# Tokens of the first expert block: formed by one-hot matrix products from SBUF, where they were gathered from DRAM

## The chip, the cores and the metric

The kernel runs on one core of a Trainium2 chip. The metric is device time in microseconds (us); the runs of the kernel before gave a median of 1525.57 us (three runs, 1522.67 to 1530.29).

## The reference

Two transformer blocks run over 512 tokens of width 1024. The first has windowed attention, a pooling branch and an MLP. The second has a mixer of retention and gated recurrences, and then a mixture of 32 experts, of which each token uses two. Only that last part matters here:

```python
e_in_group = jnp.einsum('nge,ng->ne', e_logits, jax.nn.one_hot(g_idx, N_GROUPS, dtype=jnp.float32))
top_val, top_idx = lax.top_k(e_in_group, TOP_K_INNER)
...
for e in range(N_EXPERTS):
    hid = jax.nn.silu(tok @ w_gate[e]) * (tok @ w_up[e])
    out = out + combine[:, e:e + 1] * (hid @ w_down[e])
```

## The kernel before

The kernel is written for each engine as a list of instructions with semaphores; what stands first in an engine's list runs first, and a wait holds up all that is behind it on that engine. Tokens lie on the 128 partitions in four chunks `c`. Everything up to the router is dense work on TensorE with weights that stream in on SyncE's DMA queue (SP).

The expert stage goes expert by expert, in blocks of 64 tokens (block b is expert b; 31 "static" blocks, then a loop at run time for the rest and for experts with more than 64 tokens). An expert's weights are 3 MB, in three parts of 1 MB (gate, up, down). Seven slots (`RING`) hold them: blocks 0 to 6 are loaded ahead, and block b+7 is loaded into the slot of block b when its gate and up products are done (`unit_done`, parts 0 and 1) and when its down product is done (`m_down`, part 2). All of these loads stand in SP's list, in order.

The normed rows of the tokens, `H2` (four chunks of 128 tokens by 1024), are made by ScalarE in a part of the slots of blocks 4 and 5 that is still free (`EXPF[:, 16384:20480]`), and written to the DRAM tensor `h2`. So part 2 of block 4 and part 0 of block 5 can only be loaded when `H2` is no longer needed: SP waits for the write to DRAM (`hd_out`).

The routing turns the logits into one-hots on VectorE (DVE): `OH[:, x, e]` says that choice x = (c, k) of a token is expert e, `SLOT` is the token's place in its expert, and `JHOT[:, x, j]` is the one-hot of that place. Small products on TensorE turn these into lists of row indices (L2011, into `IDXG` by L1296) and into weights (L2016, into `WS` by L1300). GpSimd then gathers a block's 64 rows from `h2` by an indirect DMA into `XG` (three buffers); a row is fetched in two halves of 512, so `XG` is 128 x 512. TensorE transposes it (`x_tr`, four transposes, L2030, into PSUM bank 2 or 3), DVE applies scale and shift (`x_copy`, L1352 and L1354, into `XT`), and TensorE does gate and up (`gate_up`, L2042), the transpose of the hidden row (L2049) and down (`down`, L2060). DVE weighs the result (L1369) and GpSimd scatters it to DRAM. TensorE's order is `x_tr(0)`, then for each b: `gate_up(b)`, `x_tr(b+1)`, `down(b-1)`, `h_tr(b)`.

Lines in what follows are those of the kernel before unless said otherwise; the changed kernel has other line numbers for the same instructions (L2030 is L2044 there, L2042 is L2056, L2016 is L2030).

Of the kernel before, what the change touches and what calls it, by code (L numbers as in the profile page):

```python
# [17 lines left out]
ALU = mybir.AluOpType  # L18
AX = mybir.AxisListType

P = 128
S = 512
D = 1024
NC = S // P
KD = D // P
# [20 lines left out]
BLOCK = 64  # L46
# [24 lines left out]
def build(nc, t):  # L71

    ctx = ExitStack()
    with ctx:
# [3 lines left out]
        def sem(name):  # L78
            return ctx.enter_context(nc.semaphore(name))
# [26 lines left out]
        PS = ctx.enter_context(nc.psum_tensor("ps", [P, 8, 512], F32))  # L106

        def ar(off, n, rows=P):
            return AR[0:rows, off:off + n]
# [68 lines left out]
        IDXG, IDXS = ar(13080, 52).bitcast(U32), ar(13132, 52).bitcast(U32)  # L178
# [11 lines left out]
        H2 = EXPF[:, 16384:20480].rearrange("p (c n) -> p c n", c=NC)  # L190
        XTR = EXPF[:, 20480:22528].rearrange("p (b k n) -> p b k n", b=2, k=KD)

        JHOT, BHOT = ar(18432, 512).rearrange("p (x j) -> p x j", x=8), ar(18944, 512).rearrange("p (x a e) -> p x a e", x=8, a=2)
# [13 lines left out]
        OH = ar(19984, 256).rearrange("p (x e) -> p x e", x=8)  # L207
# [7 lines left out]
        BONE = ar(19720, 160).rearrange("p (x b) -> p x b", x=8)  # L215
        SLOTS = [ar(0, E_UNIT), ar(E_UNIT, E_UNIT)] + [EXP[:, x, :] for x in range(RING - 2)]
        XG = ar(14336, 1536).rearrange("p (b n) -> p b n", b=3)
        XT = ar(15872, 1024).rearrange("p (b n) -> p b n", b=2)
        YB = ar(16896, 1024).rearrange("p (b n) -> p b n", b=2)
        SGM, HR = ar(17920, 128), ar(18048, 128)  # L220
# [182 lines left out]
        xr_tr, xr_a, xr_d, h2_d = [sem(x) for x in ("router_x_transposed", "router_x_first", "router_x_last", "h2_scaled")]  # L403
        rt_arg, rt_exp = sem("route_arg"), sem("route_exp")
        route_mm, jb_d, route_d, idx_d = [sem("route_" + x) for x in ("mm", "onehots", "experts", "idx")]
        hd_out, xg_in = sem("h2_out"), [sem(f"x_in{x}") for x in range(3)]
        xt_tr, xt_cp, ht_tr, ht_cp = sem("x_transposed"), sem("x_copied"), sem("h_transposed"), sem("h_copied")
# [4 lines left out]
        dn_in = [sem(f"down_in{x}") for x in range(RING - 2)] + ada_in  # L412
        gu_base, dn_base = [0] * (RING - 2) + [16 * (M0 // 2)] * 2, [0] * (RING - 2) + [16 * 12] * 2
        xg_zero, ws_cp = sem("x_zeroed"), sem("weight_copied")
        over_free, over_x, over_y = sem("overflow_slot_free"), sem("overflow_x_in"), sem("overflow_y_out")
        y_out, yc_in = [sem("y_out0"), sem("y_out1")], [sem(f"yc_in{c}") for c in range(NC)]
        fin_x, fin_d = sem("final_x"), sem("final_done")
# [42 lines left out]
        def _(sp):  # L460
# [67 lines left out]
            def expert_part(b, part, signal):  # L528
                w = slice(UNIT * part, UNIT * part + UNIT)
                sp.dma_start(SLOTS[b][:, w], t["w_exp"][b, :, w]).then_inc(signal[b], 16)  # L530
# [25 lines left out]
            sp.wait_ge(logits, NC)  # L556
            expert_part(5, 1, gu_in)
            sp.wait_ge(hd_out, 16 * NC)
            expert_part(4, 2, dn_in)
            expert_part(5, 0, gu_in)  # L560
            for b in range(RING, STATIC):
# [3 lines left out]
            with sp.Fori(0, n) as j:  # L565
                e = sp.value_load(EBI[0:1, bass.ds(j, 1)], min_val=0, max_val=N_EXP - 1)
                sp.wait_ge(over_free, j + 1)
                for part in range(3):
                    w = slice(UNIT * part, UNIT * part + UNIT)
# [298 lines left out]
        def _(dve):  # L868
            link = Link(dve, dve_link)
# [27 lines left out]
            for n, (g, q, hh) in enumerate(heads):  # L897
# [3 lines left out]
                b = 0  # L901
                hd = 2 * q + hh
                if g == 0:
# [5 lines left out]
                    w = 256  # L909
                else:  # L910
# [3 lines left out]
                    w = P  # L914
# [176 lines left out]
            for n in range(J0 + 3, J0 + 6):  # L1091
                j = n - J0 - 3
# [24 lines left out]
            for h in range(6):  # L1117
                b = 3 * (h % 2)
# [164 lines left out]
            link(dve.tensor_reduce(SLOT, SLX, AX.X, ALU.add))  # L1283
            dve.tensor_tensor(JHOT, IOTA.unsqueeze(1).broadcast_to([P, 8, BLOCK]), SLOT.unsqueeze(2).broadcast_to([P, 8, BLOCK]), ALU.is_equal).then_inc(jb_d, 1)

            dve.wait_ge(rt_exp, 1)
            link(dve.tensor_reduce(RS[:, 13, :], RS[:, 4:8, :].rearrange("p g c -> p c g"), AX.X, ALU.add))
            dve.wait_ge(rt_exp, 2)
# [135 lines left out]
        def _(pool):  # L1424
            link = Link(pool, pool_link)
# [129 lines left out]
            def gather(b, buf, index, signal):  # L1555
                pool.indirect_dma_start(XG[:, buf, :], None, halves_of_h2, bass.IndirectOffsetOnAxis(ap=index, axis=0),
                                        bounds_check=2 * S - 1, oob_is_err=False).then_inc(signal, 16)
# [5 lines left out]
            for b in range(N_EXP):  # L1563
                if b >= 3:
                    pool.wait_ge(xt_tr, b - 2)
                gather(b, b % 3, IDXG[:, b:b + 1], xg_in[b % 3])
                if b == 4:
                    pool.wait_ge(idx_d, 2)
                if b >= 4:
                    pool.wait_ge(y_cp, b - 3)  # L1570
                    scatter(b % 2, IDXS[:, b - 4:b - 3], y_out[b % 2])
# [20 lines left out]
        def _(pe):  # L1592
            pe.wait_ge(const_in, 16 * NCONST)
            norm_pe(pe, 0)
            for n in range(A0, V0):
# [3 lines left out]
                for m in range(2):  # L1599
                    last = feature(pe, n % 2, m, P, 256, U, 2 * (n % 2) + m, norm=0 if n == A0 and m == 0 else None)  # L1600
# [3 lines left out]
            for c in range(NC):  # L1604
                for k in range(KD):
                    tok = slice(P * c, P * c + P)
                    last = three(pe, PS[:, 2 + c // 2, 256 * (c % 2):256 * (c % 2) + 256], (UH[:, k, tok], UL[:, k, tok]),
                                 wpair(V0 % 2, 256 * k, 256), k == 0, k == KD - 1)
            last.then_inc(unit_done, 1)
            with pe.Fori(0, NU_B // 2) as i:  # L1610
                for s in range(2):
                    unit_is_in(pe, 2 * i + B0 + s)
                    pe.wait_ge(z_out, 2 * i + B0 + s - 1)
                    for m in range(2):
                        last = feature(pe, s, m, P, 256, U, 2 * s + m)
                    last.then_inc(unit_done, 1)
            for n in range(C0, D0):
                unit_is_in(pe, n)
                for c in range(NC):
                    for k in range(4):  # L1620
                        kk = 4 * (n - C0) + k
                        last = three(pe, PS[:, 4 + c, :], (UH[:, kk, c:S:4], UL[:, kk, c:S:4]), wpair(n % 2, 512 * k, 512), kk == 0, kk == KD - 1)
# [4 lines left out]
            for pair in range(2):  # L1627
                block_n = 7 * pair
                for m, ks in enumerate(MIX_BLOCKS):
                    bank = 3 * pair + m  # L1630
                    pe.wait_ge(z_out, C0 if bank < 4 else D0)
                    for k in ks:
                        last = three(pe, PS[:, bank, :], wpair(D0 % 2, P * block_n, P), (VH[:, 3 * pair + k, :], VL[:, 3 * pair + k, :]), k == ks[0], k == ks[-1])
# [36 lines left out]
            for n, (g, q, hh) in enumerate(heads):  # L1670
# [3 lines left out]
                b = 0  # L1674
# [3 lines left out]
                for c in range(NC):  # L1678
                    if g == 0:
                        o, k0, kn = (P, 0, P) if c == 0 else (0, P * (c - 1), 2 * P)  # L1680
                        out = PS[:, b + c // 2, 256 * (c % 2) + o:256 * (c % 2) + o + kn]
                        last = pe.matmul(out, qt[:, P * c:P * c + P], kt[:, k0:k0 + kn], start=True, stop=True)
                    else:
                        last = pe.matmul(PS[:, b, P * c:P * c + P], qt[:, P * c:P * c + P], kt[:, P * c:P * c + P], start=True, stop=True)
# [9 lines left out]
            for c in range(NC):  # L1694
                last = pe.transpose(PS[0:48, 0, P * c:P * c + P], ST[:, c, :], IDN[:, :])
# [4 lines left out]
            for c in range(NC):  # L1700
                last = pe.transpose(PS[:, 1, 48 * c:48 * c + 48], RW[:, P * c:P * c + P], IDN[0:48, 0:48])
# [4 lines left out]
            for c in range(NC):  # L1706
                last = pe.transpose(PS[0:12, 2, P * c:P * c + P], WT[:, c, :, :].rearrange("p g h -> p (g h)"), IDN[:, :])
# [29 lines left out]
            for m in range(8):  # L1737
                if m in (2, 6):
                    pe.wait_ge(t1_d, 4 if m == 2 else 3)
                last = feature(pe, n % 2, m, P, D, AT, (2, 0, 4, 6)[m // 2] + m % 2, P, 2)  # L1740
# [29 lines left out]
            for k in range(16):  # L1770
                last = pe.matmul(PS[:, 0, k:k + 1], ACC[:, P * k:P * k + P], COLS[:, 59:60], start=True, stop=True)
# [7 lines left out]
            for n in range(H0, J0 + 6):  # L1779
# [11 lines left out]
                if n < I0:  # L1791
                    h, kh = (n - H0) // 2, (n - H0) % 2
                    for c in range(NC):
                        for k in range(4):
# [4 lines left out]
                            last = three(pe, PS[:, 4 * h + c, :], (UH[:, kk, tok], UL[:, kk, tok]), wpair(n % 2, 512 * k, 512), kk == 0, kk == KD - 1)  # L1799
                else:  # L1800
                    for m in range(2):
                        last = feature(pe, n % 2, m, P, 256, U, 2 * (n % 2) + m)
# [12 lines left out]
            for m in range(2):  # L1815
                last = feature(pe, 0, m, P, 256, U, m)
# [46 lines left out]
            for h in range(7):  # L1863
                if h < 6:
                    b, r0 = 3 * (h % 2), 64 * (h % 2)
# [51 lines left out]
            for p in range(5):  # L1917
                q_, k_ = gated(p)[:2]
                both = slice(rows_of(p, 0).start, rows_of(p, 1).stop)
                for lev in range(-1, 9):  # L1920
                    if lev < 0:
                        for hh in range(2):
                            r = rows_of(p, hh)
                            bank_free(p, hh)
                            for c in range(NC):
                                last = pe.matmul(PS[:, hh, P * c:P * c + P], k_[r, P * c:P * c + P], q_[r, P * c:P * c + P], start=True, stop=True)
# [8 lines left out]
                    if lev < 7:  # L1935
                        for c in range(NC):
                            queries = right[:, :, P * c:P * c + P].rearrange("p h (n two m) -> p h n two m", two=2, m=1 << lev)[:, :, :, 1, :]
                            last = pe.matmul(PS[:, bank, :].rearrange("p (h c t) -> p h c t", h=2, c=NC)[:, :, c, :], left[:, P * c:P * c + P], queries,  # L1938
                                             start=True, stop=True)
                    elif lev == 7:  # L1940
                        pe.matmul(PS[:, bank, 0:256], left[:, 0:P], right[:, :, P:2 * P], start=True, stop=True)
                        last = pe.matmul(PS[:, bank, 256:512], left[:, 2 * P:3 * P], right[:, :, 3 * P:S], start=True, stop=True)
                    else:
                        pe.matmul(PS[:, 4, :], left[:, 0:P], right[:, :, 256:S], start=True, stop=True).then_inc(lvl_s, 1)
                        bank_free(p, 11)
                        last = pe.matmul(PS[:, 5, :], left[:, P:2 * P], right[:, :, 256:S], start=True, stop=True)
# [62 lines left out]
            for x in range(8):  # L2009
                for g in range(2):  # L2010
                    last = pe.matmul(PS[BLOCK * g:BLOCK * g + BLOCK, 0, 0:64], JHOT[:, x, :], BHOT[:, x, :, :], start=x == 0, stop=x == 7)  # L2011
            last.then_inc(route_mm, 1)
            pe.wait_ge(jb_d, 4)
            for x in range(8):
                for g in range(2):
# [10 lines left out]
            def x_tr(b, buf, x, landed, count):  # L2026

                pe.wait_ge(landed, count)
                for c in range(4):
                    last = pe.transpose(PS[:, 2 + x, P * c:P * c + P], XG[:, buf, P * c:P * c + P], IDN[:, :])  # L2030
                    if isinstance(b, int) and (b, c) == (STATIC - RING + 3, 0):
                        last.then_inc(over_free, 1)
                last.then_inc(xt_tr, 1)
# [30 lines left out]
            def loads(b):  # L2064
                return b // RING + 1
# [1 line left out]
            def down_static(b):  # L2067
                down(b, b % RING, b % 2, dn_base[b % RING] + 16 * loads(b))

            x_tr(0, 0, 0, xg_in[0], 16)  # L2070
            for b in range(STATIC):
                gate_up(b, b % RING, b % 2, b % 2, gu_base[b % RING] + 32 * loads(b))
                x_tr(b + 1, (b + 1) % 3, (b + 1) % 2, xg_in[(b + 1) % 3], 16 * ((b + 1) // 3 + 1))
                if b:
                    down_static(b - 1)
                h_tr(b, b + 1)
                if b == 8:
                    over_index()
# [5 lines left out]
            with pe.Fori(0, n) as j:  # L2084
                b = j + STATIC
# [201 lines left out]
```

## Time and profile before

| | |
|---|---|
| median of the runs | 1525.57 us |
| the profiled execution | 1524.17 us |
| its span (first to last instruction) | 1522.3 us |
| TensorE matmul busy | 1376.1 us, 90% of the span |
| DVE busy | 713.2 us, 47% |
| ScalarE busy | 391.7 us, 26% |
| GpSimd busy | 298.3 us, 20% |
| mean granted TensorE clock | 0.933 of full speed |
| bytes moved by DMA | 249.11 MB, of which 228.73 MB on the queue that SP feeds |

Busy shares are a mean over stages with different limits, and say little about one stage. What a change in the expert stage is worth has to be read there: which engine waits, for what, and whether the DMA engines run without a break.

### The profile page before, as it was taken

What the parts mean: (1) busy time and instruction counts of PE and PEld (TensorE: products, weight loads), DVE (VectorE), ACT (ScalarE), POOL (GpSimd) and SP (SyncE); (2) the same over time, 40 slices, a digit from 0 to 9 for tenths busy, and PEclk for the clock granted to TensorE, in tenths of its full rate; (3) what the DMA queues carried; (4) which work ended last, traced back from release to release, by engine and by line L of the source; (5) the groups of instructions that cost most, each with busy time, mean ns of one, the idle gap of its engine ahead of it and who ended that gap; (6) DMA issues with size and microseconds to landing.
All of it is one profiled execution on the core that took longest, in us unless ns stands there. A gap on an engine that the chain in (4) does not pass through costs nothing.

```text
span 1522.3 us, 17400 instructions
## 1 busy us (share of the span) xinstructions
PE 1376.1 (90%) x6971; PEld 1053.4 (69%) x6971; DVE 713.2 (47%) x937; ACT 391.7 (26%) x503; POOL 298.3 (20%) x280
## 2 busy tenths in 40 slices
PE   5999999999899999999979999977888959997872
PEld 4889888777788888888758887665666835554430
DVE  3324432365564554647461323287882436443234
ACT  5222544432432322223342222311112210000001
POOL 0500000001120201102000008045551113332212
PEclk9999999999999999999889999877877969999996
DMA  5222322534153453535022231000003979999964
GB/s 199 90 104 97 122 93 84 201 110 166 42 225 149 166 207 124 206 125 196 31 108 72 99 103 70 28 22 1 1 1 107 406 308 379 415 417 419 417 264 173
DMA packets 44261, 249.11 MB, mean 164 GB/s; under 512 B 10101, under 2 KB 10757, under 8 KB 17441
## 3 DMA queue, kind: packets, MB, share of 16 engines
q1 hardware_dynamic: 36514, 228.73, 39.2%
q0 software_dynamic: 7104, 17.35, 3.0%
q10 hardware_dynamic: 576, 2.10, 0.3%
q8 instruction: 47, 0.77, 0.2%
q14 instruction: 20, 0.16, 0.0%
HBM read 240.26 MB, written 17.06 MB: 169 GB/s over the span
## 4 chain that ended last, share of the span: by engine, by line
PE 75%; DMA 8%; DVE 6%; issue 3%; ACT 3%; SPq 2%; POOL 2%; POOLq 0%; ACTq 0%; DVEq 0%
PE ps L334 19%; PE ps L336 19%; PE ps L335 19%; DMA experts<-in_w_exp 6%; PE ps L2042 4%; PE ps L2060 2%; SPq L523 1%; PE ps L1938 1%; PE ps L1856 1%; PE ps L1666 1%; PE ps L288 1%; DVE raw L1157 1%; DMA arena<-h,arena 1%; DMA h<-experts 1%; DVE arena L1157 1%
## 5 line engine op out<-in xcount | busy, mean ns | idle before, releaser
L319 DVE TENSOR_TENSOR w_low<-raw,w_high 128x2048 fp32r<-128x2048 f32 x81 | 214.4, 2648 | 268.7 <-ACT w_high L315 268.7
L334 PE MATMUL ps<-u_high,w_high 128*128 128x512 f32 (+1 forms) x712 | 279.5, 392 | 0.0
L336 PE MATMUL ps<-u_high,w_low 128*128 128x512 f32 (+1 forms) x712 | 277.3, 389 | 0.0
L335 PE MATMUL ps<-u_low,w_high 128*128 128x512 f32 (+1 forms) x712 | 277.1, 389 | 0.0
L315 ACT ACTIVATE w_high<-raw 128x2048 fp32r<-128x2048 f32 x81 | 154.6, 1910 | 184.0 <-PE ps L336 153.3
L334 PEld LDWEIGHTS ps<-u_high,w_high 128*128 128x128 f32 (+1 forms) x712 | 132.9, 187 | 30.4 <-issue 1.7
L336 PEld LDWEIGHTS ps<-u_high,w_low 128*128 128x128 f32 (+1 forms) x712 | 132.9, 187 | 29.0
L335 PEld LDWEIGHTS ps<-u_low,w_high 128*128 128x128 f32 (+1 forms) x712 | 133.0, 187 | 28.2 <-issue 0.2
L334 PE MATMUL ps<-w_high,v_high 128*128 128x512 f32 x320 | 125.4, 392 | 0.0
L336 PE MATMUL ps<-w_high,v_low 128*128 128x512 f32 x320 | 125.2, 391 | 0.0
L335 PE MATMUL ps<-w_low,v_high 128*128 128x512 f32 x320 | 125.1, 391 | 0.0
L1479 POOL TENSOR_TENSOR v_low<-arena,v_high 128x1024 fp32r<-128x1024 f32 x16 | 54.1, 3383 | 265.7 <-ACT v_high L712 265.7
L2042 PE MATMUL ps<-experts,arena 128*64 128x256 f32 x736 | 88.4, 395 | 12.3 <-DMA experts<-in_w_exp 12.3
L2042 PEld LDWEIGHTS ps<-experts,arena 128*64 128x64 f32 x736 | 56.0, 142 | 38.4 <-issue 13.5
L334 PE MATMUL ps<-w_high,u_high 128*128 128x512 f32 (+1 forms) x192 | 72.9, 380 | 9.4 <-ACT w_high L315 7.6
L855 ACT ACTIVATE arena<-ps 128x128 f32<-128x128 f32 x33 | 9.2, 278 | 254.6 <-PE ps L2042 199.8
L336 PE MATMUL ps<-w_high,u_low 128*128 128x512 f32 (+1 forms) x192 | 72.6, 378 | 0.0
L335 PE MATMUL ps<-w_low,u_high 128*128 128x512 f32 (+1 forms) x192 | 72.5, 378 | 0.0
L334 PEld LDWEIGHTS ps<-w_high,v_high 128*128 128x128 f32 x320 | 60.5, 189 | 12.7 <-issue 0.2
L336 PEld LDWEIGHTS ps<-w_high,v_low 128*128 128x128 f32 x320 | 60.4, 189 | 12.7
L335 PEld LDWEIGHTS ps<-w_low,v_high 128*128 128x128 f32 x320 | 60.5, 189 | 12.4
L1359 DVE TENSOR_TENSOR arena<-arena,ps 128x128 f32<-128x128 f32 x31 | 8.9, 288 | 119.8 <-ACT arena L855 83.4
(393 smaller groups left out, 1979.5 us busy)
## 6 DMA issues: line engine op xcount, KB each, us to landing
raw<-in_w SPq DMA_DIRECT2D x82, 1024.0 KB
experts<-in_w_exp SPq DMA_DIRECT2D x69, 1024.0 KB
arena<-in_w_exp SPq DMA_DIRECT2D x30, 1024.0 KB
arena<-in_w_ada SPq DMA_DIRECT2D x24, 1024.0 KB
gates<-arena POOLq DMA_DIRECT2D x16, 256.0 KB, 3.0
arena<-gates POOLq DMA_DIRECT2D x2, 2048.0 KB, 9.2
arena<-y SPq DMA_DIRECT2D x8, 512.0 KB, 6.8
x<-in_x SPq DMA_DIRECT2D x1, 2048.0 KB, 7.3
```

The lines of the kernel that those rows point to most:

```text
L288: last = pe.transpose(PS[:, b, c * P:(c + 1) * P], XN[:, c, k * P:(k + 1) * P], IDN[:, :])
L315: act.activation(WH[:, 1 - s, :], RAW[:, 1 - s, :], ACT.Copy).then_inc(hi_ready, 1)
L319: dve.tensor_tensor(WL[:, 1 - s, :], RAW[:, 1 - s, :], WH[:, 1 - s, :].bitcast(F32), ALU.subtract).then_inc(lo_ready, 1)
L334: pe.matmul(out, a[0], b[0], start=start, stop=False)
L335: pe.matmul(out, a[0], b[1], start=False, stop=False)
L336: return pe.matmul(out, a[1], b[0], start=False, stop=stop)
L523: sp.dma_start(SLOTS[slot][:, w], e[:, w]).then_inc(gu_in[slot], 16)
L1157: dve.copy_predicated(dst, own, src).then_inc(lvl_a, 1)
L1479: pool.tensor_tensor(VL[:, 2 * s:2 * s + 2, :], SQ[:, s % 2, :, :], VH[:, 2 * s:2 * s + 2, :].bitcast(F32), ALU.subtract).then_inc(hid_lo, 1)
L1666: last = pe.matmul(PS[r0:r0 + 64, 4 + (n // 2) % 2, P * c:P * c + P], VT[:, kc, 64 * hd:64 * hd + 64], PTB[:, n % 2, x, :], start=(b == 0 ...
L2042: last = pe.matmul(PS[BLOCK * g:BLOCK * g + BLOCK, bank, 0:256], XT[:, x, P * c + BLOCK * h:P * c + BLOCK * h + BLOCK], SLOTS[slot][:, HAL ...
L2060: last = pe.matmul(PS[BLOCK * g:BLOCK * g + BLOCK, 5 + x, :], HT[:, x, BLOCK * k:BLOCK * k + BLOCK], SLOTS[slot][:, w:w + HALF], start=k = ...
```

## The change

The first block's tokens are no longer gathered. DVE makes a selection matrix `SEL` (token by place, for expert 0) from `JHOT` and the expert-0 column of `OH`: a product of 128 x 512 and a sum of its two halves, 128 x 256. TensorE multiplies `H2` by it: for each of 8 slices of 128 features, four accumulating products (one for each chunk of tokens) with a slice of `H2` (128 x 128) as the loaded weights and a chunk of `SEL` (128 x 64) as the moving side. The result is what `x_tr(0)` left in PSUM bank 2, and it signals `xt_tr` as `x_tr(0)` did. GpSimd's gathers and TensorE's transposes begin with block 1. SP waits for `xt_tr` too before it overwrites `H2`.

```diff
+        SEL8, SEL = ar(16896, 512).rearrange("p (c k j) -> p c k j", c=NC, k=2), ar(17408, 256).rearrange("p (c j) -> p c j", c=NC)
...
             sp.wait_ge(hd_out, 16 * NC)
+            sp.wait_ge(xt_tr, 1)
             expert_part(4, 2, dn_in)
             expert_part(5, 0, gu_in)
...
+            dve.wait_ge(jb_d, 3)
+            link(dve.tensor_tensor(SEL8, JHOT.rearrange("p (c k) j -> p c k j", k=2), OH[:, :, 0:1].rearrange("p (c k) e -> p c k e", k=2).broadcast_to([P, NC, 2, BLOCK]), ALU.mult))
+            dve.tensor_tensor(SEL, SEL8[:, :, 0, :], SEL8[:, :, 1, :], ALU.add).then_inc(sel_d, 1)
             dve.wait_ge(rt_exp, 1)
...
-                gather(b, b % 3, IDXG[:, b:b + 1], xg_in[b % 3])
+                if b:
+                    gather(b, b % 3, IDXG[:, b:b + 1], xg_in[b % 3])
...
             last.then_inc(route_mm, 1)
+            pe.wait_ge(sel_d, 1)
+            pe.wait_ge(h2_d, NC)
+            for k in range(KD):
+                w = P * (k % 4) + BLOCK * (k // 4)
+                for c in range(NC):
+                    last = pe.matmul(PS[:, 2, w:w + BLOCK], H2[:, c, P * k:P * k + P], SEL[:, c, :], start=c == 0, stop=c == NC - 1)
+            last.then_inc(xt_tr, 1)
             pe.wait_ge(jb_d, 4)
...
-            x_tr(0, 0, 0, xg_in[0], 16)
             for b in range(STATIC):
                 gate_up(b, b % RING, b % 2, b % 2, gu_base[b % RING] + 32 * loads(b))
-                x_tr(b + 1, (b + 1) % 3, (b + 1) % 2, xg_in[(b + 1) % 3], 16 * ((b + 1) // 3 + 1))
+                x_tr(b + 1, (b + 1) % 3, (b + 1) % 2, xg_in[(b + 1) % 3], 16 * ((b + 1) // 3 + ((b + 1) % 3 > 0)))
```

TensorE's order from the end of the routing to block 1, before (a row is a line, the operation, what it writes and reads, its shape; the semaphores in brackets are those it waits for):

```order
L2004 MATMUL ps<-arena 128x32
L2011 MATMUL ps<-arena 64x64 [waits route_onehots]
L2011 MATMUL ps<-arena 64x64 x15
L2016 MATMUL ps<-arena 64x32 [waits route_onehots]
L2016 MATMUL ps<-arena 64x32 x15
L2030 MATMUL ps<-ident,arena 128x128 [waits x_in0]
L2030 MATMUL ps<-ident,arena 128x128 x3
L2042 MATMUL ps<-arena 64x256 [waits gate_up_in0,x_copied]
L2042 MATMUL ps<-arena 64x256 x15
L2030 MATMUL ps<-ident,arena 128x128 [waits x_in1]
```

The same place in the changed kernel (its L2018 is the old L2011, its L2030 the old L2016, its L2056 the old L2042, its L2044 the old L2030; `first_tokens` is the semaphore of `SEL`, `h2_scaled` that of `H2`):

```order
L2011 MATMUL ps<-arena 128x32
L2018 MATMUL ps<-arena 64x64 [waits route_onehots]
L2018 MATMUL ps<-arena 64x64 x15
L2025 MATMUL ps<-arena,experts 128x64 [waits h2_scaled,first_tokens]
L2025 MATMUL ps<-arena,experts 128x64 x31
L2030 MATMUL ps<-arena 64x32 [waits route_onehots]
L2030 MATMUL ps<-arena 64x32 x15
L2056 MATMUL ps<-arena 64x256 [waits gate_up_in0,x_copied]
L2056 MATMUL ps<-arena 64x256 x15
L2044 MATMUL ps<-ident,arena 128x128 [waits x_in1]
```

Four transposes are gone from TensorE's list, and 32 products stand ahead of the 16 that make the block weights. On DVE the changed kernel has this between the one-hots and the first `x_copy` (L1302 is the old L1296, L1306 the old L1300, L1358 and L1360 the old L1352 and L1354):

```order
L1287 TENSOR_TENSOR arena<-arena 128x512 [waits dve_link]
L1290 TENSOR_TENSOR arena<-arena 128x512 [waits route_onehots]
L1291 TENSOR_TENSOR arena<-arena 128x256 [waits dve_link]
L1293 TENSOR_REDUCE arena<-arena 128x4 [waits route_exp]
...
L1302 TENSOR_SCALAR arena<-ps,cols 128x32 [waits route_mm]
L1303 TENSOR_SCALAR arena<-ps,cols 128x32
L1304 COPY arena<-ps 128x160
L1306 COPY arena<-ps 128x32 [waits route_mm]
L1358 TENSOR_TENSOR arena<-ps,mod_cols 128x512 [waits x_transposed,dve_link]
L1360 TENSOR_TENSOR arena<-arena,mod_cols 128x512 [waits x_copied]
```

L1290 and L1291 are new there; all else keeps its order. The copy of the block weights (L1306) still stands ahead of the first `x_copy`, and it waits for the products that now come behind the 32 new ones.

## Rows read from the trace of the kernel before

**Rows 1.** Chain that ended last: start us, duration us, engine or DMA, line.

```profile
1221.50 11.18 DMA h<-experts
1233.55 7.10 DMA arena<-h,arena
1240.70 1.13 PE ps L2030 x4
1243.39 6.40 PE ps L2042 x32
...
1252.12 3.67 PE ps L2042 x32
...
1342.78 31.67 DMA experts<-in_w_exp
```

**Rows 2.** Windows of the expert stage: length, busy us, granted clock, DMA share, GB/s.

```profile
1184.00:1232.00 48.00, 40.94 (x269) 35.94 (x269) 24.13 (x86) 16.63 (x22) 5.78 (x10) 0.89 1.01 422
...
1236.00:1240.00 4.00, 0.00 (x0) 0.00 (x0) 0.00 (x0) 0.00 (x0) 1.08 (x2) 0.50 0.99 405
...
1241.00:1250.60 9.60, 7.77 (x40) 4.25 (x38) 1.82 (x4) 0.28 (x1) 1.00 (x1) 0.59 0.08 26
1250.60:1256.00 5.40, 4.21 (x36) 2.63 (x37) 1.63 (x4) 0.16 (x1) 1.00 (x1) 1.00 0.97 356
1256.00:1259.30 3.30, 3.30 (x21) 1.39 (x21) 2.81 (x6) 0.12 (x1) 0.00 (x0) 1.00 0.30 78
...
1261.00:1458.00 197.00, 181.08 (x1272) 97.55 (x1267) 86.13 (x199) 7.78 (x28) 55.27 (x54) 0.97 1.01 416
```

**Rows 3.** Timeline, SP's own: weight loads of blocks 7 and 8.

```profile
1249.81 0.80 SPq L523 DMA_DIRECT2D arena<-in_w_exp  x2
1258.29 0.33 SPq L526 DMA_DIRECT2D arena<-in_w_exp  x1
...
1264.61 0.33 SPq L526 DMA_DIRECT2D arena<-in_w_exp  x1
```

**Rows 4.** Timeline from the routing to block 0: start us, us, engine, line.

```profile
1225.54 1.88 PEld L2004 LDWEIGHTS ps<-arena 128*128 128x128 f32 x8
...
1227.59 0.42 DVE L1281 TENSOR_TENSOR arena<-arena,ps 128x256 f32<-128x256 f32 x1 [1.94 <-PE ps L2004]
...
1228.51 0.69 DVE L1284 TENSOR_TENSOR arena<-arena 128x512 f32<-128x512 f32 x1
...
1230.91 1.83 PEld L2016 LDWEIGHTS ps<-arena 128*64 128x64 f32 x32
1231.27 0.25 DVE L1296 TENSOR_SCALAR arena<-ps,cols 128x32 uint32<-128x32 f32 x1 [0.71 <-PE ps L2011]
...
1232.69 0.80 SPq L530 DMA_DIRECT2D experts<-in_w_exp  x2
1232.92 0.19 DVE L1300 COPY arena<-ps 128x32 f32<-128x32 f32 x1 [1.02 <-PE ps L2016]
...
1241.92 0.69 DVE L1352 TENSOR_TENSOR arena<-ps,mod_cols 128x512 f32<-128x512 f32 x1 [8.81 <-PE ps L2030]
```

**Rows 5.** Windows of TensorE: L288 (two), L1771, then L1776, then the routing.

```profile
394.30:398.90 4.60, 4.60 (x22) 4.60 (x23) 2.46 (x4) 2.82 (x5) 0.00 (x0) 0.50 0.02 4
399.00:400.00 1.00, 1.00 (x12) 1.00 (x11) 0.89 (x2) 1.00 (x2) 0.00 (x0) 1.00 0.00 0
...
750.60:755.00 4.40, 4.40 (x22) 4.40 (x21) 0.00 (x0) 0.00 (x0) 1.03 (x2) 0.50 0.00 0
755.00:760.50 5.50, 5.50 (x8) 0.88 (x9) 5.31 (x7) 3.61 (x7) 0.00 (x0) 0.50 0.00 0
...
1229.20:1233.00 3.80, 3.63 (x64) 3.49 (x64) 1.90 (x10) 0.00 (x0) 0.00 (x0) 0.50 1.04 434
```

**Rows 6.** Timeline: streams of 128-column loads, at full clock and at half.

```profile
1206.61 1.87 PEld L1982 LDWEIGHTS ps<-arena,experts 128*128 128x128 f32 x16
...
749.27 5.76 PEld L1771 LDWEIGHTS ps<-cols,arena 128*128 128x128 f32 x32 [1.26 <-issue]
```

More of the change, by code:

```diff
@@ L414, in build @@
         xg_zero, ws_cp = sem("x_zeroed"), sem("weight_copied")
+        sel_d = sem("first_tokens")
         over_free, over_x, over_y = sem("overflow_slot_free"), sem("overflow_x_in"), sem("overflow_y_out")
```

## The prediction

> **What bounds the kernel now.** I read the chain of waits first. At the seam between routing and experts it is a chain of copies: the rows of `H2` go to DRAM (from 1221.50, 11.18 us), come back by the gather (7.10 us), are transposed (1.13 us), and `gate_up(0)` starts at 1243.39 [rows 1]. So TensorE stands still for want of tokens that were in SBUF all along, and that is where the change acts.
>
> What such a saving is worth depends on the rest of the stage, so I next looked at the DMA engines by windows. They run at a share of 1.01 and 422 GB/s up to 1232, and still at 0.99 from 1236 to 1240 [rows 2]: the seven slots are being filled. Then they fall to 0.08 from 1241 to 1250.6, recover for 5.4 us, drop to 0.30 up to 1259.3, and from 1261 to 1458 run at 1.01 without a break [rows 2]. The chain agrees: late in the stage it consists of waits for weights, such as the 31.67 us from 1342.78 [rows 1]. So the stage ends when the weights are in. Its bytes are fixed; what can move the end is the time in which the DMA engines stand still ahead of 1261. The two holes have a cause each. In the first, all slots are full and SP can load nothing until `gate_up(0)` is done: its next loads (block 7, parts 0 and 1) go out at 1249.81. In the second it waits for `down(0)` to free part 2, at 1258.29 [rows 3]. Both follow the end of `gate_up(0)`. **The question is therefore one number: how much earlier or later `gate_up(0)` ends.** The end of the kernel moves by as much.
>
> **The change, part by part.**
>
> *The new DVE work.* The 128 x 512 product costs what L1284 costs, 0.69 us, the 128 x 256 sum what L1281 costs, 0.42 us, with links of about 0.04 us [rows 4]. The one-hots end at 1229.20 (1228.51 + 0.69), so `SEL` is ready at about 1230.4. TensorE's loads for L2011 are through at 1230.91, when those of L2016 begin [rows 4]: `SEL` is in time, and the new products start at about 1230.9. The indices (L1296, at 1231.27) come some 0.6 us later than before. That is hidden: the gather waits for `h2` and starts at 1233.55 [rows 1], and SP saw that write done at 1232.69 [rows 4]. Without that cover it would cost the 0.6 us.
>
> *The new products.* 32 products in f32, each with a 128 x 128 piece of `H2` as weights. In the trace one f32 product shows as two records, each with a load of its own: L2004's four products have eight loads [rows 4]. So there are 64 loads of 128 columns. The clock there is 0.50, the lower level of 1.2 GHz: it was so from 1229.2 to 1233 [rows 5]. The nearest row is L2004: same type, same 128 x 128 weights, moving sides of 32 to 128 columns around our 64, half clock: 8 loads in 1.88 us, 0.235 us each [rows 4], so 15.0 us for 64. From below at this clock: L288 and L1771, 22 records in 4.60 us and in 4.40 us, 0.20 to 0.21 us each [rows 5], so 13 us. From below at any clock: L1982 at full clock, 16 loads in 1.87 us, 0.117 us each [rows 6], so 7.5 us. I take the half clock and 0.222 us, between the first two, as L2004's eight include the start of the first: **14.2 us**, ending at 1245.1.
>
> The row of L2004 can be held against a rule: the Trainium skill (TensorE: Matmul & The Clock Gate, section LDWEIGHTS) makes a load's time the number of its columns over 1.2, in ns, whatever the rows. For 128 columns that is 107 ns, and by it the 64 loads would take an estimated 6.8 us and `gate_up(0)` would end earlier than before. The f32 loads of this trace take about twice that, so I go by the trace.
>
> *What stands behind them on TensorE.* L2016, which makes the block weights, now comes after. Its loads take 1.83 us at half clock [rows 4]; with the last stream 1.9 us, to 1247.0. On DVE the copy of these weights (L1300) stands ahead of `x_copy(0)`, so `x_copy(0)` waits for L2016, not only for the new products. In the kernel before this cost nothing, as the copy was done at 1233.1, long before L1352 at 1241.92 [rows 4]. Now it is on the path: 1247.0 + 0.3 for the copy and its link = 1247.3.
>
> *From there* `x_copy(0)` takes what it took, 1.47 us (1241.92 to 1243.39) [rows 4, 1]: `gate_up(0)` starts at 1248.8, against 1243.39, **5.4 us later**. With its old 6.40 us [rows 1] it ends 5.4 us later; block 1's 3.67 us [rows 1] is the same work at full clock, so a rise of the clock earlier in it could give back up to 1.5 us or so. I count none.
>
> *What is removed.* The gather of block 0 and four transposes: they were the path before, 18.3 us of write and gather and then 1.13 us [rows 1], and are replaced by the above. Gathers 1 and 2 start 1.4 us earlier, needlessly: they are wanted after `gate_up(0)`. Gather 3 waits for `xt_tr`, as before, and goes out some 3 us later; it is wanted two blocks of 6.3 us [rows 3] after `gate_up(0)` and takes about 7 us, so it stays hidden.
>
> *The new wait on SP.* Behind it stand 2 MB (block 4 part 2, block 5 part 0) and then all later loads. They went out at 1232.69 [rows 4]; now at 1245.1. The DMA engines finish their backlog at about 1236 (the end near 1240.9, less 2 MB at 422 GB/s, 5.0 us) and then stand idle till 1245. The 2 MB arrive by about 1251, before the loads of block 7 can start (1255), so this wait adds nothing to the delay of `gate_up(0)`. Blocks 4 and 5 want them 25 us later, at 6.3 us a block [rows 3]. If `gate_up(0)` were early, this would eat at the gain: the 2 MB would then meet block 7's loads.
>
> *The sum.* +14.2 (products), +1.9 and 0.3 (weights and their copy), +1.47 (`x_copy`), all from 1230.9, less the old start 1243.39: +5.4 us. The profiled execution of 1524.17 us would be 1529.6; the runs' median is 1.40 us above it, so **1531.0 us** beside 1525.57. Bounds within this case: 13 us of products and the earlier rise, +2.7; 15.0 us, +6.2.
>
> **The rivals.**
>
> *A: the clock rises on the way.* L288's transposes, also 128-column loads, ran at 0.50 from 394.3 to 398.9 and the clock was at 1.00 from 399 [rows 5], while they still went on. If it does so here, 4.7 us after the start: 21 loads at 0.222 us, 43 at 0.117 in 5.0 us, end at 1240.6; L2016 at full clock about 1.0, copy 0.3, `x_copy` 1.47: start at 1243.4, but `gate_up(0)` in 3.67 us: end at 1247.1 against 1249.8. That is -2.7 us, **1522.9 us**. By the Trainium skill (same page, section What you observe) sustained matmuls bring the clock to full, which would make this the case. Against it stands L1771: loads without a break from 749.27 to 755.03 [rows 6], the clock at 0.50 from 750.6 on and through the first part of L1776 as well [rows 5]. L288 moves 128 columns a load, L1771 one; ours are 64. The rows don't settle it; by the stretch from 1229.2 to 1233, with loads all through at 0.50 [rows 5], I hold it the less likely: 0.14.
>
> *B: slower beyond noise, by loads and streams in series.* If a product's stream is not hidden under the next load, a record costs the load and 64 columns at half clock, about 0.1 us by L2042's 6.40 us for 16 pairs of 256 columns [rows 1]: 0.32 us, 20.6 us in all, +11.8 us, **1537.4 us**. It decides at +7.6 us (0.5%), where a record costs 0.256 us. Against it: L2004's streams of up to 128 columns passed under its 0.235 us [rows 4]. 0.09.
>
> *C: nothing moves.* If the steady stretch had slack, the shift would be absorbed: **1525.6 us**. The share of 1.01 over 197 us [rows 2] speaks against it: 0.05.
>
> **How the numbers follow.** My case gets 0.72. A change of 0.5%, 7.6 us, is about what a measurement of this kernel can tell from none; the runs before differ by as much. My case (+2.7 to +6.2), A and C lie within that bound, B beyond it. Allowing for the ends of each case and the runs' own spread: faster 0.04, same 0.81, slower 0.15. The range runs from A's and C's middle, 1524, to short of B, 1536; my case's own is 1528 to 1533.
>
> **What would show it.** In the profile after: the new products' loads, 64 records, about 14 us at a clock of 0.50, from 1230.9; L2016 behind them; a DMA hole from about 1236 to 1245 in place of the gather; `gate_up(0)` from about 1248.8; the DMA engines steady again 5 us later than 1261. The prediction is wrong if the clock rises within the new products, if `gate_up(0)` starts ahead of 1243.4, or if the steady stretch begins later but ends where it did.

## The result, and the profile after

The changed kernel took **1531.18 us** (median of 20 runs, 1526.19 to 1533.68) against 1525.86 us (20 runs, 1522.27 to 1530.29): a ratio of 1.003, with a 95% interval from 1.0019 to 1.0042. It is slower by 0.3%, less than the 0.5% that the prediction took as the least that can be told; with 20 runs on each side the sign can be told all the same: the interval does not hold 1.

The profiled execution has a span of 1526.9 us, against 1522.3. Its first 1220 us, which the change does not touch, ran 2.0 us quicker than in the profile before: the VectorE instruction that makes the one-hots `JHOT` starts at 1226.51 there (L1287), and at 1228.51 in [rows 4]. All that follows has to be compared from that point. No instruction that the change adds or moves runs ahead of it, so the 2.0 us are put down to the difference between two executions.

The chain of waits of the changed kernel, from the routing to block 1 and one later wait (start us, duration us, what; L2025 are the new products, L2030 the block weights, L2056 `gate_up`):

```profile
1227.26 1.98 PE ps L2018 x32
1229.23 13.85 PE ps L2025 x64
1243.08 1.88 PE ps L2030 x32
1246.68 5.45 PE ps L2056 x32
1254.45 3.67 PE ps L2056 x32
...
1344.75 31.70 DMA experts<-in_w_exp
```

Where [rows 1] had a write, a gather and a transpose, TensorE's own products now fill the chain. The timeline of the same stretch:

```profile
1226.51 0.69 DVE L1287 TENSOR_TENSOR arena<-arena 128x512 f32<-128x512 f32 x1
1227.23 0.69 DVE L1290 TENSOR_TENSOR arena<-arena 128x512 f32<-128x512 f32 x1
1227.96 0.42 DVE L1291 TENSOR_TENSOR arena<-arena 128x256 f32<-128x256 f32 x1
1229.16 13.73 PEld L2025 LDWEIGHTS ps<-arena,experts 128*128 128x128 f32 x64
...
1231.61 1.20 POOL L1562 DMA_INDIRECT arena<-h,arena  x1 [14.87 <-DMA h<-experts]
...
1243.01 1.79 PEld L2030 LDWEIGHTS ps<-arena 128*64 128x64 f32 x32
1243.16 0.80 SPq L532 DMA_DIRECT2D experts<-in_w_exp  x2
...
1244.98 0.19 DVE L1306 COPY arena<-ps 128x32 f32<-128x32 f32 x1 [14.68 <-PE ps L2030]
1245.21 0.69 DVE L1358 TENSOR_TENSOR arena<-ps,mod_cols 128x512 f32<-128x512 f32 x1
1246.68 5.42 PE L2056 MATMUL ps<-arena 128*64 128x256 f32 x32 [1.75 <-DVE arena L1360]
1252.14 0.81 SPq L525 DMA_DIRECT2D arena<-in_w_exp  x2
```

`SEL` is ready at 1228.38 (1227.96 + 0.42), ahead of the products. These take 13.73 us of loads. VectorE waits 14.68 us for L2030, the block weights, and not for the products, and the copy L1306 stands between them and `x_copy(0)` (L1358). SP's next load for block 7 goes out as soon as `gate_up(0)` is done. Windows of the same stretch (length, busy us of TensorE's streams, its loads, DVE, ScalarE, GpSimd, then granted clock, DMA share, GB/s):

```profile
1230.00:1232.00 2.00, 2.00 (x12) 2.00 (x11) 0.30 (x2) 0.00 (x0) 0.40 (x1) 0.50 1.00 422
...
1234.00:1236.00 2.00, 2.00 (x11) 2.00 (x11) 0.00 (x0) 0.00 (x0) 0.13 (x1) 0.50 0.20 63
1236.00:1238.00 2.00, 2.00 (x12) 2.00 (x11) 0.00 (x0) 0.00 (x0) 0.00 (x0) 0.50 0.00 0
1242.00:1244.00 2.00, 2.00 (x25) 1.88 (x25) 0.00 (x0) 0.00 (x0) 0.00 (x0) 0.50 0.00 0
...
1250.00:1252.00 2.00, 2.00 (x18) 1.04 (x14) 0.00 (x0) 0.00 (x0) 0.00 (x0) 0.93 0.06 21
```

The DMA engines are empty from 1236 to 1243, as SP now waits, and again while `gate_up(0)` keeps all slots. The clock is at 0.50, the level of 1.2 GHz, through all the products and rises inside `gate_up(0)`, somewhat earlier in it than before.

### The profile page after: what moved, and what is told of

The parts are those of the page before. It is cut to its first block, busy times and chain, and to the rows that moved or that the text cites. A ratio compares the mean times of both kernels' runs of the same rounds, so it can differ in the third digit from the quotient of the medians.

```text
span 1526.9 us, 17522 instructions
## 1 busy us (share of the span) xinstructions
PE 1384.5 (91%) x7031; PEld 1063.8 (70%) x7031; DVE 712.6 (47%) x939; ACT 391.6 (26%) x503; POOL 296.9 (19%) x279
## 4 chain that ended last, share of the span: by engine, by line
PE 77%; DMA 7%; DVE 7%; issue 3%; ACT 2%; POOL 2%; SPq 2%; POOLq 0%; DVEq 0%; ACTq 0%
PE ps L335 19%; PE ps L337 19%; PE ps L336 19%; PE ps L2056 4%; DMA experts<-in_w_exp 4%; DMA arena<-in_w_exp 2%; PE ps L2074 2%; PE ps L1945 2%; SPq L525 1%; PE ps L1863 1%; PE ps L1673 1%; PE ps L2025 1%; PE ps L289 1%; PE ps L1847 1%; DVE raw L1160 1%
## 5 line engine op out<-in xcount | busy, mean ns | idle before, releaser
L2056 PE MATMUL ps<-experts,arena 128*64 128x256 f32 x736 | 89.0, 397 | 17.4 <-DMA experts<-in_w_exp 17.2
L2056 PEld LDWEIGHTS ps<-experts,arena 128*64 128x64 f32 x736 | 55.9, 142 | 44.0 <-issue 15.2
```

The lines of the kernel that those rows point to most:

```text
L2056: last = pe.matmul(PS[BLOCK * g:BLOCK * g + BLOCK, bank, 0:256], XT[:, x, P * c + BLOCK * h:P * c + BLOCK * h + BLOCK], SLOTS[slot][:, HAL ...
```

## The experiments

Four of the kernels (e1 to e4) ran on one chip beside 35 runs of the kernel before (median 1526.43 us), the others on another beside 19 (1525.97 us). Each ratio is against those runs. Differences from the changed kernel's 1531.18 us are between medians of different sets, and the three medians of the kernel before differ by up to 0.6 us. "Counted from the routing" means from the start of the 128 x 160 product that opens this stage's TensorE work.

**e1: the wait alone.** Does SP's new wait cost anything by itself? The kernel before, with only this line:

```diff
             sp.wait_ge(hd_out, 16 * NC)
+            sp.wait_ge(xt_tr, 1)
             expert_part(4, 2, dn_in)
```

> The kernel before, with SP's new wait for xt_tr alone; tokens still gathered. My theory (the end of gate_up(0) sets the end): the 2 MB go out at about 1241.9, when x_tr(0) is done, and land by about 1247.5, ahead of block 7's loads (1249.8), so +0 us (within 1 us). The rival (SP's new wait is what costs, by starving the DMA engines for the 2 MB): +5 us, as much as the whole change.

Measured: 1523.17 us (12 runs), ratio 0.9979 [0.9967, 0.9991]: 3.3 us faster, where nothing was expected. A miss, and in the direction opposite to the theory that the wait costs. Rows of its chain:

```profile
1234.17 6.48 DMA arena<-h,arena
1240.69 1.13 PE ps L2031 x4
1243.39 5.89 PE ps L2043 x32
```

and a window within the gather:

```profile
1238.00:1239.00 1.00, 0.00 (x0) 0.00 (x0) 0.00 (x0) 0.00 (x0) 0.01 (x1) 0.50 0.52 189
```

With the 2 MB held back the DMA engines run empty during gather 0 (a share of 0.52 here, where [rows 2] has 0.99), and it took 6.48 us instead of 7.10 [rows 1]. Counted from the routing, `gate_up(0)` ended 1.9 us earlier: 0.6 of it is the gather, 0.8 a write of `h2` that went out sooner, and 0.5 an earlier rise of the clock. The last two also differ between profiles of the same program: in e8, which is the kernel before up to this point, `gate_up(0)` starts 0.7 us later than in the kernel before and lasts 5.90 us. And this profiled execution is only 1.1 us shorter behind the routing than that of the kernel before. So the gather explains 0.6 of the 3.3 us; the remainder was not settled. For the change it is enough that the wait alone costs nothing here.

**e2: the copy of the block weights later.** The changed kernel, with these two lines moved from ahead of `x_copy(0)` to behind it:

```diff
-            dve.wait_ge(route_mm, 3)
-            link(dve.tensor_copy(WS[:, 0:N_EXP], PS[:, 7, 0:N_EXP]))
...
             x_copy(0, 0)
+            dve.wait_ge(route_mm, 3)
+            link(dve.tensor_copy(WS[:, 0:N_EXP], PS[:, 7, 0:N_EXP]))
```

> The changed kernel, with DVE's copy of the block weights behind x_copy(0). My theory: x_copy(0) starts right behind the new products, and gate_up(0) then waits only for TensorE to finish L2030, 1.9 us after the products; it starts 1.7 us earlier, so the time is 1.5 to 2 us below the changed kernel's, +3.5 us on the kernel before. If the copy's place is no part of the path: +5.3 us, as the changed kernel.

Measured: 1527.84 us (12 runs), ratio 1.0012 [0.9999, 1.0025], which cannot be told from the kernel before; 3.3 us less than the changed kernel, more than the 1.5 to 2 expected. TensorE's rows:

```profile
1233.54 13.92 PE L2025 MATMUL ps<-arena,experts 128*128 128x64 f32 x64
1247.38 1.92 PE L2030 MATMUL ps<-arena 128*64 128x32 f32 x32
1249.11 4.68 PE L2056 MATMUL ps<-arena 128*64 128x256 f32 x32
```

`gate_up(0)` now stands directly behind L2030: `x_copy(0)` runs beside the block weights. Its start moves 1.95 us earlier from the routing (23.57 to 21.62 us); what is saved is the copy with its link and `x_copy(0)` itself, 0.3 and 1.47 in the prediction's sum. The other 0.7 us of its earlier end is a shorter `gate_up(0)`, 4.68 us.

**e3: TensorE kept busy.** Rival A's other half: what are the products worth at full clock? The changed kernel, with five products of 512 columns into PSUM that nobody reads, put into TensorE's pauses in the routing:

```diff
+            def busy(n):
+                for _ in range(n):
+                    pe.matmul(PS[:, 1, :], IDN[:, :], X[:, 0, 0:HALF], start=True, stop=True)
...
             router_x(3)
+            pe.wait_ge(xr_d, 3)
+            pe.wait_ge(xr_a, 3)
+            busy(1)
             router_logits(3)
+            busy(3)
...
+            for _ in range(1):
+                pe.matmul(PS[:, 3, :], IDN[:, :], X[:, 0, 0:HALF], start=True, stop=True)
             pe.wait_ge(jb_d, 3)
```

> The changed kernel, with five idle-time products of 512 columns on TensorE (into PSUM that nobody reads) in the gaps of the routing, so that the clock does not fall ahead of the new products. Each should last 0.85 us at full clock. If the half clock is the price of the new products: their 64 loads take 7.5 us in place of 13.9, L2030 about 1 us in place of 1.9, gate_up(0) 3.7 us in place of 5.4 to 6.4; gate_up(0) ends about 9 us earlier than in the changed kernel, some 4 us earlier than in the kernel before; time 1521 to 1523. If the price of a load does not follow the clock, or the clock falls all the same: as the changed kernel, +5 us.

Measured: 1523.59 us (12 runs), ratio 0.9978 [0.9966, 0.999], just above the 1521 to 1523 expected. TensorE's rows, then windows:

```profile
1232.29 7.36 PE L2035 MATMUL ps<-arena,experts 128*128 128x64 f32 x64
1239.58 1.13 PE L2040 MATMUL ps<-arena 128*64 128x32 f32 x32
1242.45 6.61 PE L2066 MATMUL ps<-arena 128*64 128x256 f32 x32 [1.74 <-DVE arena L1360]
```

```profile
1238.00:1240.00 2.00, 2.00 (x29) 1.93 (x30) 0.00 (x0) 0.00 (x0) 0.86 (x1) 1.00 0.41 138
...
1241.00:1242.00 1.00, 0.00 (x0) 0.00 (x0) 0.97 (x2) 0.00 (x0) 0.72 (x1) 0.80 0.50 164
1242.00:1244.00 2.00, 1.55 (x8) 0.98 (x10) 0.40 (x1) 0.00 (x0) 0.00 (x0) 0.50 1.02 426
```

The same 64 records take 7.36 us at clock 1.00, 0.115 us each, and `gate_up(0)` starts 9.2 us earlier than in the changed kernel, counted from the routing: 6.6 by these records, 0.8 by the block weights, and 1.8 by the routing's own products, which the higher clock shortened too. A part of the expectation failed: the clock fell while TensorE stood waiting for `x_copy(0)` (0.80 in the window from 1241, without a product in it), and `gate_up(0)` took 6.61 us at the lower level, so that its end gained 8.0 us. The time followed the end: 7.6 us less than the changed kernel.

**e6: the products twice.** Does the time follow the end of `gate_up(0)` in the other direction too, and does a longer stream raise the clock? The changed kernel, making the same products a second time:

```diff
-            for k in range(KD):
+            for k in [*range(KD)] * 2:
```

> The changed kernel with its 32 new products made twice (same result). If the end of the kernel moves by as much as the end of gate_up(0): 64 more records at the measured 0.217 us, +13.9 us on the changed kernel, +19 us on the kernel before, 1545 us. If the steady stretch has slack that absorbs a shift: less than half of that.

Measured: 1543.08 us (4 runs), ratio 1.0111 [1.0092, 1.013]: 11.9 us over the changed kernel for an end of `gate_up(0)` that lies 13.6 us later; 13.9 was expected for both. Its products, then two windows within them:

```profile
1232.05 27.57 PE L2025 MATMUL ps<-arena,experts 128*128 128x64 f32 x128
```

```profile
1240.00:1250.00 10.00, 10.00 (x48) 10.00 (x49) 0.00 (x0) 0.00 (x0) 0.00 (x0) 0.50 0.00 0
1250.00:1260.00 10.00, 10.00 (x55) 9.88 (x55) 0.00 (x0) 0.00 (x0) 0.00 (x0) 0.50 0.00 0
```

0.215 us a record again, and a clock of 0.50 to the end of them.

**e4: the other operand moves.** 64 loads of 128 columns were the cost, so here `SEL` is loaded and the rows of `H2` stream past it, 512 columns at a time: 8 products in place of 32. The tokens then come out as rows in PSUM; ScalarE copies them to block 0's gather buffer, and the transposes of before follow. The block weights come behind these, e2's move is in it, and SP waits for these products.

```diff
-            for k in range(KD):
-                w = P * (k % 4) + BLOCK * (k // 4)
-                for c in range(NC):
-                    last = pe.matmul(PS[:, 2, w:w + BLOCK], H2[:, c, P * k:P * k + P], SEL[:, c, :], start=c == 0, stop=c == NC - 1)
-            last.then_inc(xt_tr, 1)
+            for c in range(NC):
+                for g in range(2):
+                    last = pe.matmul(PS[BLOCK * g:BLOCK * g + BLOCK, 2, :], SEL[:, c, :], H2[:, c, HALF * g:HALF * g + HALF], start=c == 0, stop=c == NC - 1)
+            last.then_inc(sel_d, 1)
...
+            act.wait_ge(sel_d, 2)
+            act.activation(XG[:, 0, :], PS[:, 2, :], ACT.Copy).then_inc(sel_d, 1)
...
+            x_tr(0, 0, 0, sel_d, 3)
+            block_weights()
```

> The selection with its operands exchanged: SEL (64 columns) is loaded and H2 moves, 512 columns a product, 8 products in pairs on the two halves of the array; the rows land where the gather put them, ScalarE copies them to XG, and x_tr(0) transposes them as before. L2030's products stand behind x_tr(0), and DVE's copy of the weights behind x_copy(0). SP waits for the products. If 128-column loads are the price: 16 records in pairs, 6.8 us at half clock and less if the clock rises, copy 0.8, transposes 0.7 to 1.1, x_copy 1.5: gate_up(0) starts at about 1240 to 1241.5 (by the clock of the profile before) and ends at 1244 to 1247, so 3 to 6 us below the kernel before. If what costs is that one block's tokens are made on TensorE at all, in whatever form: as the changed kernel, +5 us.

Measured: 1519.65 us (12 runs), ratio 0.9967 [0.995, 0.9983]: better than both kernels. TensorE's rows, then windows:

```profile
1230.75 4.42 PE L2027 MATMUL ps<-experts,arena 128*64 128x512 f32 x16
1235.93 0.66 PE L2048 MATMUL ps<-ident,arena 128*128 128x128 f32 x4 [0.76 <-ACT arena L862]
1236.52 1.13 PE L2034 MATMUL ps<-arena 128*64 128x32 f32 x32
1238.10 3.67 PE L2060 MATMUL ps<-arena 128*64 128x256 f32 x32 [0.45 <-issue]
```

```profile
1230.00:1232.00 2.00, 2.00 (x23) 1.23 (x22) 1.83 (x10) 0.00 (x0) 0.00 (x0) 0.50 1.00 422
1232.00:1234.00 2.00, 2.00 (x10) 0.56 (x8) 0.03 (x1) 0.00 (x0) 1.20 (x1) 0.90 1.04 438
1234.00:1236.00 2.00, 1.24 (x7) 0.21 (x4) 0.00 (x0) 0.70 (x2) 1.02 (x1) 1.00 0.87 335
```

4.42 us instead of 13.73 for the same selection, and the clock rises within it, so that the transposes, the block weights and `gate_up(0)` all run at 1.00. `gate_up(0)` ends 12.1 us earlier than in the changed kernel, counted from the routing. Against e2, which ran on the same chip and has the copy in the same place, the time is 8.2 us less: the price of the choice of operand, with the clock and the order that go with it. Against the kernel before one end stays open: e1, with SP's wait alone, was 3.3 us faster, and how much of that is in e4 too was not tried.

**e5: e4 with e3's five products.**

> The exchanged operands, and TensorE kept busy in the routing's gaps by five products that nobody reads. If the clock and the end of gate_up(0) are what counts: the routing's own products and the new ones run at full clock (3.4 us in place of 4.4 for the new ones, about 1.8 us less ahead of them), gate_up(0) ends some 2.8 us earlier than with exchanged operands alone, and the second DMA hole shrinks by as much: about 2.5 us below that kernel, 1517 us. If the stage is already bound by the weights from its start once the operands are exchanged: no difference, 1519.5 us.

Measured: 1517.36 us (8 runs), ratio 0.9946 [0.9928, 0.9965].

```profile
1228.82 3.72 PE L2037 MATMUL ps<-experts,arena 128*64 128x512 f32 x16
...
1235.46 5.36 PE L2070 MATMUL ps<-arena 128*64 128x256 f32 x32 [0.45 <-issue]
```

The start gained 1.8 us on e4, but in the profiled execution `gate_up(0)` ran mostly at the lower level, which gave 1.7 us of it back. Its median is 2.3 us below e4's; the two were measured on different chips, so what the five products add here is not settled.

**e8: SP's order alone.** In the second hole of [rows 2] SP stands waiting for `down(0)` (block 7, part 2), while `gate_up(1)` has already freed the room for block 8's first two parts, which come next in its list. The kernel before, with gate and up of block b+1 listed ahead of down of block b (the two new functions are the halves of `expert_weights`):

```diff
+            gate_up_weights(RING)
             for b in range(RING, STATIC):
-                expert_weights(b)
+                if b + 1 < STATIC:
+                    gate_up_weights(b + 1)
+                down_weights(b)
```

> The kernel before with SP's list reordered as in the run above, nothing else. If a hole ahead of the steady stretch is paid one for one: block 8's gate and up parts go out at about 1255.9 (after gate_up(1)) in place of 1258.7, the hole of 1256 to 1259.3 closes, -2 to -3 us, 1523 us. If holes there are not paid: 0.

Measured: 1522.9 us (12 runs), ratio 0.998 [0.9967, 0.9992], as the first case of the expectation had it. SP's own rows (start us, duration from the first to the last of a group), then windows where the second hole was:

```profile
1251.46 6.83 SPq L566 DMA_DIRECT2D arena<-in_w_exp  x4
...
1259.94 0.33 SPq L571 DMA_DIRECT2D arena<-in_w_exp  x1
```

```profile
1258.00:1259.00 1.00, 1.00 (x7) 0.43 (x8) 0.97 (x3) 0.00 (x0) 0.00 (x0) 1.00 0.77 148
1259.00:1260.00 1.00, 1.00 (x7) 0.15 (x3) 0.76 (x3) 0.00 (x0) 0.00 (x0) 1.00 0.76 287
```

Four parts now go out ahead of the down part of block 7. The second hole all but closes (a share of 0.76 at the least, where [rows 2] has 0.30 over 3.3 us), and `gate_up(0)` ends where it did, within 0.3 us.

**e7: e5 with e8's order.**

> As the run with exchanged operands and TensorE kept busy, and SP's list reordered: the gate and up parts of block b+1 stand ahead of the down part of block b, the order in which they are used. If holes in the DMA engines' work ahead of the steady stretch are what the end is made of: the second hole (waiting for down(0)) goes too, 1 to 3 us more off, 1514 to 1516 us. If not: as that run.

Measured: **1514.74 us** (6 runs), ratio 0.993 [0.9913, 0.9947], the lowest median of all. Its timeline, then windows:

```profile
1227.16 3.65 PE L2051 MATMUL ps<-experts,arena 128*64 128x512 f32 x16
1233.74 3.67 PE L2084 MATMUL ps<-arena 128*64 128x256 f32 x32 [0.45 <-DVE arena L1375]
1237.45 11.37 SPq L569 DMA_DIRECT2D arena<-in_w_exp  x4
1239.59 1.12 PE L2072 MATMUL ps<-ident,arena 128*128 128x128 f32 x4 [2.17 <-DMA arena<-h,arena]
1242.25 5.72 PE L2084 MATMUL ps<-arena 128*64 128x256 f32 x32 [1.34 <-DVE arena L1375]
```

```profile
1238.00:1240.00 2.00, 0.41 (x2) 0.42 (x3) 0.41 (x2) 0.00 (x0) 0.00 (x0) 0.90 0.97 340
1240.00:1242.00 2.00, 0.91 (x5) 0.51 (x3) 1.23 (x2) 0.00 (x0) 0.52 (x1) 0.50 1.02 422
...
1246.00:1248.00 2.00, 2.00 (x17) 1.04 (x14) 0.00 (x0) 0.00 (x0) 0.00 (x0) 0.89 0.00 0
```

Block 0 is now so early that block 1 waits 2.17 us for gather 1, and the clock falls in that pause: `gate_up(1)` takes 5.72 us. That is the next wait, and it leaves a DMA hole of some 4 us behind it, of which the last window shows two.

## Why the prediction was right

The forecast was 1531.0 us and the median 1531.18; the chain that was to give it is the one in the trace. That the two lie within 0.2 us is luck in part: the runs spread over 7.5 us, the forecast was built on a kernel before of 1525.57 (three runs; 1525.86 over 20), and in the profile the end of `gate_up(0)` moved by 4.3 us, not by the 5.4 forecast. Step by step:

- *The cover of `SEL` and of the indices* held: `SEL` was ready 0.8 us ahead of the products, and GpSimd's first gather (now block 1's) went out at 1231.61, where block 0's stood before [rows 1] if the 2.0 us of the head are taken off.
- *The new products*: 64 records, forecast 14.2 us at 0.222; 13.73 us at 0.215 measured, at 0.50 all through. Loads and streams did not add up in series, which rules B out: it needed 0.256. B's own price had a slip that changed nothing here: 6.40 us for 16 products of two records each is 0.05 us for the 64 columns of one record, not 0.1, so B was 0.27 us a record and about 1534 us.
- *The clock* did not rise as rival A had it. It stayed at 0.50 over 13.73 us, and in e6 over 27.57. By the Trainium skill (TensorE: Matmul & The Clock Gate, section What you observe) sustained matmuls bring the clock to full; these did not. e3, where the clock was up already ahead of the routing's products, shows what it is worth: 7.6 us of time; of the 9.2 us by which `gate_up(0)` starts earlier there, the records are 6.6.
- *Block weights and their copy on the path*: forecast 1.9 and 0.3; VectorE's wait is on L2030, and L2030's loads took 1.79 us. With `x_copy(0)` put beside them (e2) `gate_up(0)` starts 1.95 us earlier.
- *The start of `gate_up(0)`*: forecast 5.4 us later; counted from the routing 5.29.
- *Its length* was left at the old value, with up to 1.5 us named as what the clock might give back; it gave back 0.95 (5.45 us in the chain, against 6.40 in [rows 1]). So the end moved by 4.3 us and not 5.4: this is the term that was mis-sized. In the profiled execution it is hidden by what came later: the last `down` product of the 31 static blocks lay 5.1 us later, and the 54 us behind it, whose instructions the change does not touch, took 1.5 us more (the span is 4.6 us longer with a head 2.0 us shorter: 6.6 in all).
- *SP's wait adds nothing*: its 2 MB went out at 1243.16 and the loads of block 7 at 1252.14, behind the end of `gate_up(0)`. e1 agrees that the wait costs nothing; that the time fell by 3.3 us there was not foreseen.
- *The end of the kernel follows the end of `gate_up(0)`, through the DMA engines' idle time*, which rules C out. Over all runs, as differences from the kernel before, in us: the end of `gate_up(0)` counted from the routing; the DMA engines' idle time, summed over 60 windows of 1 us from 3 us ahead of the routing's 128 x 160 product, as 1.015, the share of the steady stretch, less the share; and the median of the runs.

| | end of `gate_up(0)` | DMA idle | median |
|---|---|---|---|
| changed kernel | +4.3 | +3.7 | +5.3 |
| e1 wait alone | -1.9 | -3.4 | -3.3 |
| e2 weights late | +1.7 | +1.8 | +1.4 |
| e3 kept busy | -3.7 | -3.7 | -2.8 |
| e4 rows moving | -7.7 | -8.6 | -6.8 |
| e5 e4 and e3 | -7.9 | -9.0 | -8.6 |
| e6 products twice | +17.9 | +17.8 | +17.1 |
| e7 e5 and order | -10.2 | -7.6 | -11.2 |
| e8 order alone | +0.3 | -2.2 | -3.1 |

Eight of nine medians lie within 1.8 us of the idle time, over 27 us from the lowest to the highest. The end of `gate_up(0)` does as well: eight of nine lie within 1.4 us of it. The columns part in two kernels, and not the same way. In e8 the end of `gate_up(0)` stood still, the idle time fell and the time with it. In e7 the idle time falls short by 3.6 us, and the end of `gate_up(0)` by 1.0; six runs and one profiled execution do not say why. The first two columns come from one execution of each kernel and the third from many: within the profiled executions the change of the span from the routing on differs from that of the idle time by -0.9 (e8) to +4.0 us (e5). So idle time prices such an edit to some 2 to 4 us, and that it is the link between the two ends rests on e8 alone.

What the change was up against: it took an 18 us path of transfers out, and the 1.1 us of transposes behind it, and put 64 loads at the lower clock in its place, plus 2.2 us that had been hidden. The idea of it pays: e4 lies 6.8 us below the kernel before, and 3.5 us below e1. That the change was a loss has three parts, which the experiments took out one by one: the wide operand as the one that is loaded (e4 against e2, 8.2 us), the lower clock in which it is loaded (e3, 7.6 us, not to be added to the first), and the place of the copy (e2, 3.3 us).

## What to carry to other kernels

In a product of a wide operand with a narrow selection, count the loads for either order of the operands before choosing: here 64 loads at 0.215 us against 16 streams in 4.42 us, and an added transpose cost less than the difference. When something becomes the tail of a chain, look at what stands behind it in each engine's list: the place of a copy that used to be free (the block weights) put 2 us on the path. Where a stage ends when its bytes are in, price an edit by the DMA engines' idle time ahead of the steady stretch, and trust the price to a few us only.

## What was not expected of the hardware

- TensorE busy without a break did not mean a rising clock: 128 records of 128-column loads with 64 columns moving stayed at 0.50 for 27.57 us (e6), while the 16 records of 512 columns moving in e4 saw it rise within their 4.42 us. In [rows 5] L288's 128-column loads with 128 columns moving saw it rise, L1771's did not.
- The clock at a given place is not fixed: e5 and e7 have the same instructions up to `gate_up(0)`, which took 5.36 us in the one's profile and 3.67 in the other's.
- The gather of one block took 6.48 us with 2 MB of weights held back (e1), and 7.10 beside them [rows 1]; in e8, beside them too, 7.50. These are single gathers, and the two beside the weights differ by 0.4 us.
